# Hybrid decoder trunk: the modulation vectors of the later layers, computed on VectorE instead of TensorE

### Which function is being tuned?

```python
def reference(x, c, ...):
    c_act = jax.nn.silu(c)
    for l in range(DEPTH):                       # 4 layers, D_MODEL = 1024
        shift, scale, gate = jnp.split(c_act @ ada_w[l] + ada_b[l], 3, axis=-1)
        if l < N_A:                              # layers 0, 1
            h = modulate(rmsnorm(x, norm_g[l]), shift, scale)
            y = pool_mixer(h, a_w_in[l], a_w_group[l], a_scale[l], a_w_out[l])
        else:                                    # layers 2, 3
            if l == N_A:
                kb, vb = shared_kv_blocks(x, c_act, kv_norm_g, kv_ada_w, kv_ada_b, w_kv)
            h = modulate(rmsnorm(x, norm_g[l]), shift, scale)
            y = swa_sink_mixer(h, kb, vb, pos_bias, mask, b_w_in[j], b_sinks[j], b_w_out[j])
        x = x + gate[:, None, :] * y
    return rmsnorm(x, final_g)
```

### What was edited?

The 22 jobs of layers 1 to 3 and of the shared K/V leave TensorE. Their weights are laid out on the host with outputs on partitions: a partition holds, for each of 4 outputs, the 1024 weights in a row. `c_act` goes as bf16 through a scratch in HBM to a tile `cb` that holds all 1024 values on every partition. VectorE then does four instructions per job, each multiplying 1024 weights by `cb` and accumulating into one column of `acc`, and the addition of the bias. A tile has two jobs: one spread over the ends of groups `gi` 1 and 2, one over four steps of the loop of `tmp` and residuals. The buffer is freed by VectorE's result instead of TensorE's. Layer 0's jobs and the `"f"` jobs stay.

```diff
-_jobs0 = [("f", g, kh) for g in GORD for kh in range(2)] + [("ad", 1, hp) for hp in range(6)]
-_jobs1 = [("ad", 4, hp) for hp in range(4)] + [("ad", 2, hp) for hp in range(6)] + [("ad", 3, hp) for hp in range(6)]
...
+ADJ = [("ad", L, hp) for L, n_hp in ((1, 6), (4, 4), (2, 6), (3, 6)) for hp in range(n_hp)]
+_places = ([(0, t, n) for t in (5, 6, 7) for n in range(2)] + [(0, 8, 0)]
+           + [(1, t, n) for t in range(1, 8) for n in range(2)] + [(1, 8, 0)])
+VJOBS = dict(zip(_places, ADJ))
...
@@ tensor
-                        if job[0] == "f":
-                            for kc in range(4):
-                                fold(("f", 1, job[1], job[2] * 4 + kc), aux[:, 0:2048], aux[:, 2048:4096], kc)
-                        else:
-                            ad(job, aux[:, 0:4096])
+                        for kc in range(4):
+                            fold(("f", 1, job[1], job[2] * 4 + kc), aux[:, 0:2048], aux[:, 2048:4096], kc)
@@ scalar
                     if gi == 3 and nx == ("halo",):
-                        act.wait_ge(s_mm, MM[JOB_ORDER[-1]])
+                        act.wait_ge(s_ad, AD[JOB_ORDER[-1]])
                         table(0)
@@ vector
+            def ad_job(key, n):
+
+                if n == 0:
+                    dve.wait_ge(s_aux, AUXV[key])
+                    dve.wait_ge(s_cb, 16)
+                    dve.wait_ge(s_ad, AD[key] - 1)
+                dve.scalar_tensor_tensor(out=aux[:, n * 1024:(n + 1) * 1024], in0=aux[:, n * 1024:(n + 1) * 1024], scalar=1.0,
+                                         in1=cb[:], op0=ALU.mult, op1=ALU.mult,
+                                         accum_out=acc[:, n:n + 1]).then_inc(s_am, 1)
+                if n == 3:
+                    ad_out(key)
...
-                    if JOBS.get((l, t, gi), ("",))[0] == "ad":
-                        ad_out(JOBS[(l, t, gi)])
+                    if gi in (1, 2) and (l, t, 0) in VJOBS:
+                        ad_job(VJOBS[(l, t, 0)], 2 * gi - 2)
+                        ad_job(VJOBS[(l, t, 0)], 2 * gi - 1)
...
                     if c >= 2:
                         residual(c - 2)
+                    if 3 <= c < 7 and (l, t, 1) in VJOBS:
+                        ad_job(VJOBS[(l, t, 1)], c - 3)
@@ gpsimd
-                    pool.wait_ge(s_mm, MM[("f", 1, pj[1], pj[2] * 4 + 3)] if pj[0] == "f" else MM[pj])
+                    if pj[0] == "f":
+                        pool.wait_ge(s_mm, MM[("f", 1, pj[1], pj[2] * 4 + 3)])
+                    else:
+                        pool.wait_ge(s_ad, AD[pj])
...
-                    pool.dma_start(out=aux[:, 0:4096], in_=ada[L * 6 + hp]).then_inc(s_aux, 16)
+                    pool.dma_start(out=aux[:, 0:4096], in_=adaT[ADJ.index(job)]).then_inc(s_aux, 16)
...
-            pool.wait_ge(s_mm, MM[JOB_ORDER[-1]])
+            pool.wait_ge(s_ad, AD[JOB_ORDER[-1]])
             pool.dma_start(out=kvw[:], in_=wkv).then_inc(s_kw, 16)
@@ sync
+                if n == 1:
+                    sp.wait_ge(s_acti, 1)
+                    sp.dma_start(out=cscr, in_=cact[:]).then_inc(s_cs, 16)
+                if n == 2:
+                    sp.wait_ge(s_cs, 16)
+                    sp.dma_start(out=cb[:], in_=cscr.rearrange("p k -> (p k)").unsqueeze(0).to_broadcast([128, 1024])
+                                 ).then_inc(s_cb, 16)
```

More of the change, by code:

```diff
@@ L43 @@
 JOBS = {}
-_jobs0 = [("f", g, kh) for g in GORD for kh in range(2)] + [("ad", 1, hp) for hp in range(6)]
-_jobs1 = [("ad", 4, hp) for hp in range(4)] + [("ad", 2, hp) for hp in range(6)] + [("ad", 3, hp) for hp in range(6)]
-for _i, _j in enumerate(_jobs0):
+for _i, _j in enumerate(("f", g, kh) for g in GORD for kh in range(2)):
     JOBS[(0, 1 + _i // 2, 2 * (_i % 2))] = _j
-for _i, _j in enumerate(_jobs1):
-    JOBS[(1, 1 + _i // 2, 2 * (_i % 2))] = _j
-JOB_ORDER = [JOBS[(l, t, gi)] for l, t in A_ST for gi in range(4) if (l, t, gi) in JOBS]
+ADJ = [("ad", L, hp) for L, n_hp in ((1, 6), (4, 4), (2, 6), (3, 6)) for hp in range(n_hp)]
+_places = ([(0, t, n) for t in (5, 6, 7) for n in range(2)] + [(0, 8, 0)]
+           + [(1, t, n) for t in range(1, 8) for n in range(2)] + [(1, 8, 0)])
+VJOBS = dict(zip(_places, ADJ))
+JOB_ORDER = [JOBS[(l, t, gi)] for l, t in A_ST for gi in range(4) if (l, t, gi) in JOBS] + [VJOBS[p] for p in _places]
 AD_ORDER = [("ad", 0, hp) for hp in range(6)] + [j for j in JOB_ORDER if j[0] == "ad"]
@@ L110, in build_nc @@
     adab = din("adab", [128, 112])
-    ada = din("ada", [28, 128, 4096])
+    ada = din("ada", [6, 128, 4096])
+    adaT = din("adaT", [22, 128, 4096])
     wuT = din("wuT", [2, 4, 128, 4096])
@@ L128, in build_nc @@
     x3 = nc.dram_tensor("x3", [8, 128, 8, TB], F32, kind="Internal").ap()
+    cscr = nc.dram_tensor("cscr", [128, 8], BF16, kind="Internal").ap()
     uscr = nc.dram_tensor("uscr", [4, 128, 4096], BF16, kind="Internal").ap()
@@ L150, in group, with job_groups @@
             holder[b] = key
-    def job_groups(job, l):
-        if job[0] == "f":
-            for kc in range(4):
-                group(("f", 1, job[1], job[2] * 4 + kc), "a")
-        else:
-            group(job, "a")
+    def job_groups(job):
+        for kc in range(4):
+            group(("f", 1, job[1], job[2] * 4 + kc), "a")
     group(("sta", 0, 0), None)
@@ L179, in build_nc @@
             if (l, t, gi) in JOBS:
-                job_groups(JOBS[(l, t, gi)], l)
+                job_groups(JOBS[(l, t, gi)])
         for c in range(8):
@@ L265, in build_nc @@
     AD = tally(AD_ORDER)
+    AM = tally((j, n) for j in ADJ for n in range(4))
     GS = tally([j[1] for j in AD_ORDER if j[2] == 3])
@@ L293, in build_nc @@
         v = at("v", 156288, [8, 16 + TA], F32)
-        sS = [at("sA", 173344, [2, 16 + TA], F32), at("sB", 177280, [2, 16 + TA], F32)]
-        sz = at("sz", 181536, [8, TA], BF16)
+        sS = [at("sA", 172032, [2, 16 + TA], F32), at("sB", 175968, [2, 16 + TA], F32)]
+        sz = at("sz", 179904, [8, TA], BF16)
+        cb = at("cb", 187520, [1024], BF16)
         rs = at("rs", 189728, [512], F32)
@@ L337, in build_nc @@
         ident = at("ident", 191776, [128], F32)
+        acc = at("acc", 211712, [4], F32)
         pb = st_.enter_context(nc.psum_tensor("pb", [128, 8, 512], F32))
@@ L353, in build_nc @@
         s_ad = sem("s_ad")
+        s_am = sem("s_am")
         s_gs = sem("s_gs")
@@ L376, in build_nc @@
         s_gb = sem("s_gb")
+        s_cs = sem("s_cs")
+        s_cb = sem("s_cb")
         s_us = sem("s_us")
@@ L804, in _ @@
                                        func=AF.Silu).then_inc(s_z, 1)
-                    if JOBS.get((l, t, gi), ("",))[0] == "f":
+                    if (l, t, gi) in JOBS:
                         _, fg, kh = JOBS[(l, t, gi)]
@@ L927, in ad_out @@
                 c0 = mod_col(L, hp)
-                dve.wait_ge(s_mm, MM[key])
-                dve.tensor_tensor(out=mods[:, c0:c0 + 4], in0=pb[:, BANK[key], 0:4], in1=adab_sb[:, c0:c0 + 4],
-                                  op=ALU.add).then_inc(s_ad, 1)
+                if L == 0:
+                    dve.wait_ge(s_mm, MM[key])
+                else:
+                    dve.wait_ge(s_am, AM[(key, 3)])
+                dve.tensor_tensor(out=mods[:, c0:c0 + 4], in0=pb[:, BANK[key], 0:4] if L == 0 else acc[:],
+                                  in1=adab_sb[:, c0:c0 + 4], op=ALU.add).then_inc(s_ad, 1)
                 if hp == 3:
@@ L1210, in job_in @@
                 else:
-                    _, L, hp = job
-                    pool.dma_start(out=aux[:, 0:4096], in_=ada[L * 6 + hp]).then_inc(s_aux, 16)
-            for n in range(14):
+                    pool.dma_start(out=aux[:, 0:4096], in_=adaT[ADJ.index(job)]).then_inc(s_aux, 16)
+            for n in range(15):
                 job_in(n)
@@ L1223, in _ @@
             pool.dma_start(out=W[4][:], in_=wo[1, 0]).then_inc(s_slot[4], 16)
-            for n in range(14, len(JOB_ORDER)):
+            for n in range(15, len(JOB_ORDER)):
                 job_in(n)
-            pool.wait_ge(s_mm, MM[JOB_ORDER[-1]])
+            pool.wait_ge(s_ad, AD[JOB_ORDER[-1]])
             pool.dma_start(out=kvw[:], in_=wkv).then_inc(s_kw, 16)
@@ L1391, in prep_inputs @@
     sinks = np.ascontiguousarray(np.broadcast_to(sk.reshape(1, 32), (128, 32)))
-    ada = [pkn(ada_w[l][:, p * 512:(p + 1) * 512], 8) for l in range(4) for p in range(6)]
-    ada += [pkn(kv_ada_w[:, p * 512:(p + 1) * 512], 8) for p in range(4)]
+    ada = [pkn(ada_w[0][:, p * 512:(p + 1) * 512], 8) for p in range(6)]
+    adaT = [(ada_w[L] if L < 4 else kv_ada_w)[:, p * 512:(p + 1) * 512].reshape(8, 128, 4, 128).transpose(3, 2, 1, 0)
+            .reshape(128, 4096) for _, L, p in ADJ]
     wuT = np.empty((2, 4, 128, 4096), np.float32)
@@ L1406, in prep_inputs @@
     shared = {
-        "vecs": f32(vecs), "adab": f32(adab), "ada": f32(np.stack(ada)),
+        "vecs": f32(vecs), "adab": f32(adab), "ada": f32(np.stack(ada)), "adaT": f32(np.stack(adaT)),
         "wuT": wuT, "wgr": wgr, "wz": wz, "wo": wo,
```

### Where does the old version spend its time?

The page is one execution under the profiler, slowest core; times in us unless marked ns, Lnnn a source line. Parts: engine busy times, 40 slices in busy tenths (PEclk is TensorE's granted clock), DMA queues, the critical chain, the costliest instruction groups (busy, mean ns, idle before and its releaser), DMA issues.

```text
span 2537.0 us, 42413 instructions; the slowest of 8 cores (2531.4 to 2537.0 us)
## 1 busy us (share of the span) xinstructions
PE 2430.5 (96%) x14888; PEld 1189.5 (47%) x14888; DVE 1532.2 (60%) x2254; ACT 1354.8 (53%) x2034; POOL 42.3 (2%) x80
## 2 busy tenths in 40 slices
PE   3999999999999999999999998799999999999996
PEld 1444444444445444444444454344444444444443
DVE  0555665576666766567665762555555565666666
ACT  3544444443434533444343445677777677777764
POOL 1000000000000000000000000000000000000000
PEclk7999999999999999999999999899999999999997
DMA  9962433232417644334342367122233642223221
GB/s 178 172 141 52 96 87 90 63 80 79 94 61 149 129 84 88 71 58 80 79 95 48 76 128 185 67 100 100 101 105 123 179 127 102 100 101 127 113 94 67
DMA packets 48364, 258.08 MB, mean 102 GB/s; under 512 B 6432, under 2 KB 24864, under 8 KB 30752
## 3 DMA queue, kind: packets, MB, share of 16 engines
q1 hardware_dynamic: 37936, 181.43, 20.9%
q0 software_dynamic: 10224, 73.93, 19.2%
HBM read 256.79 MB, written 72.48 MB: 130 GB/s over the span
## 4 chain that ended last, share of the span: by engine, by line
PE 90%; ACT 4%; DMA 3%; issue 2%; DVE 1%; POOL 0%; DVEq 0%; ACTq 0%; SPq 0%; POOLq 0%
PE pb L547 18%; PE pb L553 18%; PE pb L581 17%; PE pb L673 9%; PE pb L699 8%; PE pb L652 7%; PE pb L612 2%; PE pb L625 2%; ACT pe L855 2%; PE pb L470 2%; DMA W<-ada 2%; PE pb L503 2%; PE pb L478 1%; PE pb L634 1%; DMA xn<-x 1%
## 5 line engine op out<-in xcount | busy, mean ns | idle before, releaser
L547 PE MATMUL pb<-h,W 128*128 128x476 bf16 (+1 forms) x2304 | 473.8, 364 | 9.3 <-ACT h L724 6.0
L553 PE MATMUL pb<-h,W 128*128 128x476 bf16 (+1 forms) x2304 | 471.5, 363 | 0.0
L581 PE MATMUL pb<-m,W 128*128 128x476 bf16 (+1 forms) x2304 | 465.6, 362 | 1.2 <-DVE m L1019 1.1
L782 ACT ACTIVATE v<-pb,vecs_sb 128x476 f32<-128x476 f32 (+1 forms) x256 | 167.6, 655 | 407.8 <-PE pb L547 407.8
L724 ACT ACTIVATE h<-tmp,mods,gs 128x476 bf16<-128x476 f32 (+2 forms) x272 | 212.3, 792 | 248.6 <-DVE tmp L943 248.4
L547 PEld LDWEIGHTS pb<-h,W 128*128 128x128 bf16 x2304 | 224.0, 98 | 241.7 <-issue 13.8
L581 PEld LDWEIGHTS pb<-m,W 128*128 128x128 bf16 x2304 | 223.0, 97 | 240.3 <-issue 2.8
L553 PEld LDWEIGHTS pb<-h,W 128*128 128x128 bf16 x2304 | 225.4, 98 | 234.3
L855 ACT ACTIVATE pe<-pb 128x1024 bf16<-128x1024 f32 x256 | 248.5, 1022 | 55.0 <-PE pb L612 52.5
L652 PE MATMUL pb<-h,W 128*128 128x512 bf16 x1024 | 247.3, 386 | 12.4 <-ACT q L871 12.1
L803 ACT ACTIVATE sz<-pb 128x476 bf16<-128x476 f32 (+1 forms) x288 | 158.0, 563 | 155.7 <-PE pb L553 151.8
(11 more groups left out here) (108 smaller groups left out, 2112.5 us busy)
## 6 DMA issues: line engine op xcount, KB each, us to landing
xn<-x SPq DMA_DIRECT2D x16, 2048.0 KB, 10.4
xq<-x SPq DMA_DIRECT2D x16, 2048.0 KB, 8.8
aux<-ada POOLq DMA_DIRECT2D x23, 1024.0 KB, 11.1
x<-xq SPq DMA_DIRECT2D x16, 1024.0 KB, 12.6
y<-xq SPq DMA_DIRECT2D x16, 1024.0 KB, 4.3
xA<-xT SPq DMA_DIRECT2D x8, 1904.0 KB, 9.3
x<-xA SPq DMA_DIRECT2D x16, 952.0 KB, 3.7
xA<-x SPq DMA_DIRECT2D x8, 1904.0 KB, 9.6
```

Of the source, the lines that this page charges most:

```text
L547: i_ = pe.matmul(pb[:, b, :T], lhsT=w[:, k * 512 + j * 128:k * 512 + (j + 1) * 128], rhs=h[:, k, :T], start=(k == 0), stop=(k == 7))
L553: i_ = pe.matmul(pb[:, b, :T], lhsT=w[:, 4096 + k * 512 + j * 128:4096 + k * 512 + (j + 1) * 128], rhs=h[:, k, :T], start=(k == 0), stop=( ...
L581: i_ = pe.matmul(pb[:, b, :T], lhsT=w[:, (kk % 8) * 1024 + c * 128:(kk % 8) * 1024 + (c + 1) * 128], rhs=m[:, kk, :T], start=(n == 0), sto ...
L782: act.activation(out=v[:, sl + j, 16:16 + T], in_=src[:, :T], func=AF.Identity, scale=vecs_sb[:, col:col + 1]).then_inc(s_u, 1)
```

### How fast was the old version?

| | before |
|---|---|
| measured time, median of 3 runs | 2536.34 us (2535.51 to 2542.73) |
| the profiled execution's own time | 2538.57 us |
| its span on the slowest core, core 4 | 2537.0 us |
| TensorE matmul busy | 2430.5 us (96%) |
| VectorE busy | 1532.2 us (60%) |
| ScalarE busy | 1354.8 us (53%) |
| DMA, mean over the span | 102 GB/s |

### Did it help?

New time over old: 0.9967, so close to no change.

The kernel after takes 2529.8 us (median of 6 runs, 2528.25 to 2533.64) against 2537.83 us for the kernel before in the same comparison: a ratio of 0.9967 (95% interval 0.9955 to 0.9978), 8.0 us less. That is faster by a third of a per cent, with an interval that leaves out 1. The time is just inside the predicted range, but the gain is only half of the forecast: 17.6 us were to come from the jobs and 1 to 2 us were to be given back. All times from here on are medians of runs outside the slow state, in which the cores of a die show a lower clock and the time is some per cent longer.

What follows compares the result with a forecast made beforehand. The prediction took TensorE to bound stage A: 2536.3 us less 17.6 us for 22 jobs gives 2518.7, and with 1 to 2 us allowed for later loads and misfits, 2520 us, range 2515 to 2530.

Steps and rivals of the forecast that it cites:

- The saving: Stage A, TensorE's queue: 22 jobs leave at 0.80 us each, 17.6 us in all, bringing 2536.3 to 2518.7 us.
- VectorE's work in the tiles: Stage A's tiles: 5 us per job on VectorE fits waits of 5.78 us (`sz`) and 1.95 us per residual step.
- Late weights in the residual loop: Residual loop, stage A: weights taking 25 us delay next input some 5 us in 10 tiles, about 2568 us; chance 0.06.
- The end of stage A: Stage A's end: next weights start a few microseconds later, buffer freed by VectorE; 1 to 2 us allowed, including misfits.

### Why was the prediction right in its direction and wrong in its size?

**The main cause of what was measured.** The change takes about 17.6 us from TensorE, and the kernel gets 8.0 us of it; nearly all that is missing is lost in one place, the end of stage A. There the loads of the next stage's weights wait for the last modulation job, because that job's buffer is where the K/V weights go. The request comes 9.5 us later, against TensorE's work, than when TensorE did the job. Those loads and the load of layer 2's second input tile share busy DMA engines, so that tile lands later too, and TensorE's pause before it grows: from the start of the last group of stage A to TensorE's restart it was 60.4 us before and 69.0 us after (mean of 8 cores). Two kernels show it. With the query weights requested ahead of that wait and all 22 jobs still on VectorE, the kernel took 2519.98 us, 18.6 us less than the kernel before measured beside it (2538.54). With the late request alone put into the kernel before, it took 2547.30 us instead of 2538.54. That the 2529.8 us still lie inside the predicted 2515 to 2530 is due to the width of the range: the gain came out at half of the forecast.

**The saving: right.** The prediction took a job at 0.80 us, from the start of the job to the start of the next group, and not at the 0.94 us of its span. A tile with two jobs became 1.59 us shorter (80.45 to 78.86 us), so 22 jobs make about 17.5 us. With 21 of the 22 jobs moved and the last left on TensorE the kernel was 16.5 us faster, where 21 x 0.80 = 16.8 us.

**VectorE's work in the tiles: right, with one reading that was too simple.** A job was put at 5 us in four pieces of 1.24 us; the pieces took 1.22 us and an accumulator read of 0.08 us that overlaps all but a little. The first job was to fit into a wait of 5.78 us for `sz`, and 1.61 us of it were left in the tile shown. The second job was to find a wait of 1.95 us in each of four residual steps. The first of the four waited only 0.61 us before the change; but all four together waited 6.48 us, the pieces fitted into that sum, and 1.68 us were left. TensorE stayed the bound in the tiles.

**Late weights in the residual loop: did not happen.** The way to a slower kernel was that the second job's weights land after 25 us, as the longest load of 51.1 us into that buffer was taken to say. That load lay ahead of these jobs; of the jobs' own, the longest took 34.9 us before the change. After it, the 22 jobs' weights landed in a median of 8.8 us on core 4, one in 34.0 us, and VectorE shows no wait for them.

**The end of stage A: the term that failed.** The prediction said that the next weights start "a few microseconds later", since VectorE now frees their buffer, and allowed 1 to 2 us for that and for all that doesn't fit. The mechanism was named; its size was wrong. The delay was 9.5 us (0.7 us after the start of the last group before, 10.2 us after) and the cost 8.6 us. Two things were there to be read. VectorE lags behind TensorE at that place by itself: before the change its last operation for group 2 ended at 1508.2 us where TensorE had left the group at 1505.1, and to these 3 us come the 5 us of the job. That makes 8 of the 9.5 us. And the transfers had no slack: the chain of the kernel before already held the 23.2 us of the second input tile's load right before TensorE's restart, so a request that comes later by some time moves the end by nearly that time (9.5 us later cost 8.6; the late request alone, 9.1 us later, cost 9.0, in the mean of the 8 cores). The prediction looked at the start of the loads and not at what lands last.

**What else was in the two profiles.** The last job also holds back ScalarE, whose exponentials for layer 2 wait 0.79 us for it, then `sz` and `m`, so that TensorE waits 2.03 us for `m` in the last projection instead of 1.13 us. On four of the eight cores the granted clock fell behind this wait (0.50 on core 0 from 1506 to 1509 us), and the last 96 matmuls began another 1.7 us later; before the change it stayed at 1.00 there on all eight. With the query weights requested early the wait was still 2.04 us, the clock fell on six cores, and the gain was whole, so these losses hide behind the transfers.

In the profiled execution after the change, the four cores of one die also took 0.7 to 1.3 us more over the last tile of layer 0: 76.6 to 77.2 us from one output projection to the next, where the other cores took 75.87. The granted clock there was 0.92 to 0.94 in windows of 10 us in which TensorE was busy throughout. On the same cores it fell to 0.81 for some microseconds in the last projection (19.7 to 19.8 us instead of 18.32 for 96 matmuls). The kernel with the last job left on TensorE and the one with the query weights requested early, with the same jobs in that tile, showed neither. Why the clock fell stays open; the loss in layer 0 may be part of the 1 us of the missing 9.6 that the end of stage A doesn't explain.

The Trainium skill, in "DMA: Bandwidth & Descriptors", section "Issuing engines are not separate DMA queues", says that DMAs started by ScalarE, SyncE or GpSimd run on the same 16 DMA engines and interleave. The trace agrees: the input tile, issued by SyncE, took 31.2 us to land where GpSimd's weight loads had been requested 27 us ahead of it, and 23.2 us where they had been requested 36 us ahead.

### What carries over to other kernels?

When work moves to an engine that has idle time, list what waits for its result, also only for its buffer: a load that was released by the fast engine is now released at the end of the slower engine's queue. At a change of stage, count from the request of the first byte to the landing that the bounding engine needs; if the DMA engines are busy all that time, nearly every microsecond of delay in the request is paid. A load that doesn't need the freed buffer should stand ahead of the one that does.

### What did the runs show of the hardware that was not expected?

The weight loads of the stage change and the input tile behind them took nearly a fixed time as a whole. From the first request to the landing of the tile it was, in the mean of the 8 cores, 57.8 us before, 56.9 after, 57.3 with the last job left on TensorE, 57.7 with the query weights first, and 57.7 with the late request in the kernel before (single cores 55.0 to 59.5; the landing is taken as the issue plus its time to land). Before and after the change the DMA engines' busy share in between was 0.89 to 1.09 in windows of 6 us on core 4. So the stretch from the last group to the restart can be added up from where the request stands: 0.7 + 57.8 us before, 10.2 + 56.9 us after, 9.8 + 57.7 us with the late request alone, and 1.9 us each time from the landing to the restart, make the measured 60.4, 69.0 and 69.4 us.

A multiplication of 1024 bf16 weights with accumulation takes 1.22 us on VectorE, near the 1.15 us of a scalar_tensor_tensor of 952 f32 elements without accumulation, while a plain bf16 product of 1024 elements in the later layers takes 0.69 us. No gain from bf16 shows in this form; whether the accumulation is the reason was not tested.

TensorE's pause costs more than its length. After it the granted clock is 0.50, the lower of the two levels of 1.2 and 2.4 GHz, and the first 8 matmuls of 512 columns take 3.37 us until the next begins. The kernel before the change pays the same 3.37 us, so this is no part of the 8.6 us. The kernel with the query weights first has a pause of only 1.62 us on core 4, and there these 8 matmuls take 1.72 us. Windows of core 4 after the change (us; busy us and instructions of PE, PEld, DVE, ACT and POOL; granted clock, DMA share, GB/s):

```profile
1549.00:1555.00 6.00, 0.00 (x0) 0.00 (x0) 0.00 (x0) 0.00 (x0) 0.00 (x0) 0.56 0.94 370
1555.00:1561.00 6.00, 3.42 (x9) 1.22 (x10) 0.00 (x0) 4.19 (x8) 0.00 (x0) 0.50 0.44 126
1567.00:1573.00 6.00, 6.00 (x30) 2.73 (x28) 1.29 (x2) 3.96 (x7) 0.00 (x0) 1.00 0.01 1
```

The Trainium skill, in "TensorE: Matmul & The Clock Gate", section "What's actually happening", has the engine at 1.2 GHz when idle and at 2.4 GHz once it has been busy for a while; the trace agrees, with 0.50 at the restart and 1.00 in the window from 1567 us.
